# Token sums made in the turned layout, new places for several steps, and the third weight sum of groups 3 and 5 on VectorE

## The chip, the cores and the metric

The kernel runs on all 8 cores of one Trainium2 chip. Each core computes one block of 128 tokens of the result and gets its whole sequence of 512 tokens; cores 0 to 3 work on the first sequence, 4 to 7 on the second. There is no traffic between cores. The metric is the device time of the slowest core in microseconds (us).

## The reference, cut to what matters

Two layers, each a token mixer and a SwiGLU channel mixer, on (1, 512, 1024) inputs in float32:

```
def pool_mixer(h, w_pool, b_pool, scale):      # layer 0
    # for each of 4 windows w, on its 256 columns: mean over the window minus the token itself,
    # then a 256 x 256 product and a bias
    y = concat(groups) * scale
def swiglu_ffn(h, w_gate_up, w_down):
    gu = h @ w_gate_up                          # 1024 x 5632
    return (silu(gu[:, :2816]) * gu[:, 2816:]) @ w_down
x = x + pool_mixer(rms_norm(x, norm_mix[0]), ...)
x = x + swiglu_ffn(rms_norm(x, norm_ffn[0]), ...)
x = x + attention_mixer(rms_norm(x, norm_mix[1]), ...)   # layer 1
x = x + swiglu_ffn(rms_norm(x, norm_ffn[1]), ...)
```

The change touches the start of the program (the pooling mixer) and the first SwiGLU.

## The kernel before, in words

Each engine has its own instruction stream, written out by hand in order; semaphores tie them together. Every large product is made from operands split in a high and a low part: ScalarE copies the high part (`split_hi`, `operand_hi`), VectorE subtracts it for the low part (`split_lo`, `operand_lo`), and TensorE adds three products, high x high, high x low, low x high (`by_part`; the names in the rows are `w_hi`, `w_lo`, `op_hi`, `op_lo`).

**Opening.** TensorE runs `WARM` products on junk, spreads the row `pool_scale` over the partitions (`scale_row`), runs `WARM` again, then makes the band products: for each of 4 token tiles t, 8 products with a band matrix that VectorE has scaled with the norm of the tile (`scaled_band`). ScalarE copies the result (`pooled`), and `pool_out(t)` multiplies it with the pooling weights, which VectorE has scaled in 8 pieces (`scaled_weight`; pieces 4 to 7 belong to the second weight transfer). VectorE then adds x with its bias (`biased(t)`, `mixed(t)`), ScalarE squares, VectorE normalises (`first_norm(t)`), and TensorE turns the tokens (`turn_op(n)`: four 128 x 128 transposes into a bank of PSUM), from where ScalarE and VectorE make the operands' high and low part.

**First SwiGLU.** The gate and up columns are in six groups, group 0 with 256 columns and groups 1 to 5 with 512. Group 0 is made by 8 `plain_step`s of 12 products. Groups 1 to 5 use seven products each instead of eight (`ORDER`: A11, A12, S2, S1, S3, S4, A22), of sums of tokens and of weights. Before, the token sums s_f are made from the normalised tokens `h_f`, S1 and S2 on VectorE (`token_sums`), S3 and S4 on GpSimd, and then turned by TensorE like the tokens: 16 turns in all (`TURNED`), 8 of tokens and 8 of sums, two of the latter between the last plain steps and six between the products of group 1. The weight sums of a group are made in place in the raw buffers: the first on VectorE (`first_sum`), the second, third and last on GpSimd (in group 1 the second on VectorE). A group's unit u is split into one of three ring buffers, for the second product ahead or so; SyncE (SP) issues the loads in program order and waits until the slot of `raw` is free.

The lines of the profile: 581 and 589 are products of split operands, 595 turns, 574 the products of the attention, 601, 605 and 608 the warming and scale products, 621 and 624 the band products, 638 the pooling products; on VectorE 1374 is a weight's low part, 1378 an operand's, 1403 `biased`, 1412 `scaled_weight`, 1440 `first_sum`, 1453 `mixed`, 1460 `first_norm`, 1583 the product of gate and up; on ScalarE 993 is a weight's high part, 1032 the root of the first norms, 1048 `product_copy`; on GpSimd 1865 is the third sum.

## Time and profile before

| | us |
|---|---|
| median of 3 runs | 559.34 |
| the runs | 559.34, 559.33, 589.09 |
| the profiled execution | 559.72 |
| its span, slowest core (6) | 558.1 |
| spans of cores 0 to 7 | 553.8, 555.0, 554.0, 557.7, 555.1, 553.2, 558.1, 555.8 |

The span runs from the first to the last instruction of a core; the execution's own time has some start and end around it. A busy TensorE is one with instructions in it, not one at its peak: matmuls overlap, so the mean length of one is greater than the distance between two. The time between the starts of two rows tells the pace.

### The profile page before, as it was taken

The numbers are of one execution on the slowest core, as the hardware profiler recorded it, in microseconds if no ns is written. First come the engines' busy times: TensorE is split into PE (matmuls) and PEld (weight loads), VectorE is DVE, ScalarE is ACT, GpSimd is POOL, SyncE is SP. The second block draws the span as 40 slices with busy tenths as digits, with TensorE's granted clock in tenths as the row PEclk, the third lists the DMA queues.
The fourth block names the chain that finished last, engine by engine and source line by source line (L and its number), as shares of the span: only waits on it lengthen the run. The fifth ranks groups of instructions, "written<-read, shape, count | busy, mean of one in ns | idle before, by whom it ended". The sixth has DMA issues, their size and how long they took to land.

```text
span 558.1 us, 7909 instructions; the slowest of 8 cores (553.2 to 558.1 us)
## 1 busy us (share of the span) xinstructions
PE 547.1 (98%) x2646; PEld 452.0 (81%) x2646; DVE 402.2 (72%) x401; ACT 277.0 (50%) x330; POOL 85.6 (15%) x45
## 2 busy tenths in 40 slices
PE   8999999999999999999999999999999999999997
PEld 3977788888888788888888788888989887888986
DVE  2589866782767976662467976673799879998985
ACT  4465374232441641521341641563767669778772
POOL 3002450005033330006033330000302000000000
PEclk9999999999999999999999999999999999999999
DMA  7944008251054056430054054463555799999981
GB/s 229 238 156 151 0 2 225 78 174 53 0 150 152 2 153 224 117 111 1 0 156 147 1 155 154 142 190 55 191 182 176 254 253 332 295 332 313 334 312 39
DMA packets 42216, 86.89 MB, mean 156 GB/s; under 512 B 1729, under 2 KB 7489, under 8 KB 42178
## 3 DMA queue, kind: packets, MB, share of 16 engines
q1 hardware_dynamic: 41888, 86.32, 50.3%
q8 instruction: 23, 0.38, 0.3%
q10 hardware_dynamic: 290, 0.07, 0.1%
q14 instruction: 15, 0.12, 0.1%
HBM read 85.86 MB, written 0.52 MB: 155 GB/s over the span
## 4 chain that ended last, share of the span: by engine, by line
PE 88%; DVE 6%; ACT 3%; issue 3%; DVEq 0%; ACTq 0%
PE bank L589 50%; PE bank L581 25%; PE bank L574 5%; PE bank L595 4%; PE bank L621 2%; DVE w_lo L1374 1%; DVE x L1453 1%; PE bank L638 1%; PE bank L605 1%; ACT w_hi L993 1%; PE bank L601 1%; PE bank L608 1%; ACT h_f L1029 1%; DVE wsum L1440 0%; DVE act_lo L1378 0%
## 5 line engine op out<-in xcount | busy, mean ns | idle before, releaser
L1374 DVE TENSOR_TENSOR w_lo<-raw,w_hi 128x2048 fp32r<-128x2048 f32 (+1 forms) x57 | 136.0, 2394 | 43.2 <-ACT w_hi L993 43.0
L993 ACT ACTIVATE w_hi<-raw 128x2048 fp32r<-128x2048 f32 (+1 forms) x58 | 108.9, 1888 | 82.8 <-PE bank L589 82.8
L589 PE MATMUL bank<-w_lo,op_hi 128*128 128x512 f32 x312 | 83.9, 391 | 3.2 <-DVE w_lo L1374 3.2
L581 PE MATMUL bank<-w_hi,op_hi 128*128 128x512 f32 x312 | 85.8, 397 | 0.7 <-ACT p L1048 0.7
L589 PE MATMUL bank<-w_hi,op_lo 128*128 128x512 f32 x312 | 83.8, 390 | 0.9 <-DVE op_lo L1378 0.9
L589 PEld LDWEIGHTS bank<-w_lo,op_hi 128*128 128x128 f32 x312 | 58.3, 188 | 16.6 <-issue 4.4
L589 PEld LDWEIGHTS bank<-w_hi,op_lo 128*128 128x128 f32 x312 | 58.4, 188 | 14.1 <-issue 1.7
L581 PEld LDWEIGHTS bank<-w_hi,op_hi 128*128 128x128 f32 x312 | 56.9, 188 | 12.2 <-issue 1.5
L581 PE MATMUL bank<-w_hi,act_hi 128*128 128x512 f32 x176 | 48.6, 394 | 0.0
L589 PE MATMUL bank<-w_hi,act_lo 128*128 128x512 f32 x176 | 47.8, 389 | 0.0
L589 PE MATMUL bank<-w_lo,act_hi 128*128 128x512 f32 x176 | 47.8, 389 | 0.0
L1374 DVE TENSOR_TENSOR w_lo<-in_op,w_hi 128x2048 fp32r<-128x2048 f32 x18 | 41.0, 2288 | 5.5 <-ACT w_hi L993 5.5
L1854 POOL TENSOR_TENSOR raw<-raw,wsum 128x2048 f32<-128x2048 f32 x4 | 18.5, 4614 | 136.8 <-DVE w_lo L1374 99.3
L1374 DVE TENSOR_TENSOR w_lo<-wsum,w_hi 128x2048 fp32r<-128x2048 f32 x13 | 29.8, 2289 | 13.3 <-ACT w_hi L993 13.3
L589 PEld LDWEIGHTS bank<-w_lo,act_hi 128*128 128x128 f32 x176 | 33.0, 188 | 7.0
L589 PEld LDWEIGHTS bank<-w_hi,act_lo 128*128 128x128 f32 x176 | 33.0, 188 | 7.0
L581 PEld LDWEIGHTS bank<-w_hi,act_hi 128*128 128x128 f32 x176 | 32.4, 188 | 6.2
L993 ACT ACTIVATE w_hi<-in_op 128x2048 fp32r<-128x2048 f32 x18 | 34.3, 1915 | 5.8 <-PE bank L589 5.8
L993 ACT ACTIVATE w_hi<-wsum 128x2048 fp32r<-128x2048 f32 x13 | 24.9, 1914 | 17.2 <-PE bank L589 17.2
L1877 POOL TENSOR_TENSOR wsum<-raw,raw 128x2048 f32<-128x2048 f32 x5 | 23.1, 4616 | 56.3 <-DVE w_lo L1374 56.3
L1124 ACT ACTIVATE p<-p 128x512 f32<-128x512 f32 x10 | 6.3, 632 | 46.5 <-DVE p L1550 46.5
L1865 POOL TENSOR_TENSOR raw<-raw,raw 128x2048 f32<-128x2048 f32 x5 | 23.1, 4630 | 6.4 <-DVE raw L1447 6.4
(215 smaller groups left out, 830.5 us busy)
## 6 DMA issues: line engine op xcount, KB each, us to landing
raw<-w_gu SPq DMA_DIRECT2D x28, 1024.0 KB, 8.5
raw<-w_down SPq DMA_DIRECT2D x14, 1024.0 KB, 10.9
in_op<-w_gu SPq DMA_DIRECT2D x12, 1024.0 KB, 16.6
raw<-w_qkv SPq DMA_DIRECT2D x6, 1024.0 KB, 7.2
in_op<-w_down SPq DMA_DIRECT2D x6, 1024.0 KB, 21.4
raw<-w_o SPq DMA_DIRECT2D x4, 1024.0 KB, 5.2
raw<-w_gu SPq DMA_DIRECT2D x4, 512.0 KB, 15.7
wsum<-w_gu SPq DMA_DIRECT2D x2, 1024.0 KB, 12.3
```

The source lines that it names most:

```text
L574: ins = pe.matmul(out, a[i], w[j], start=bool(start and n == 0), stop=bool(stop and n == 2), skip_group_check=True)
L581: pe.matmul(out, a[0], w[0], start=bool(start), stop=False, skip_group_check=True)
L589: ins = pe.matmul(out, a[i], w[j], start=False, stop=bool(last and stop), skip_group_check=True)
L595: ins = pe.transpose(out[:, blk(c)], src[:, blk(c)], ident[:, :])
L601: pe.matmul(bank[:, 0, :], junk[:, 0:P], junk[:, :], start=True, stop=True)
L621: ins = pe.matmul(bank[:, c, col + lo:col + BAND], rows, win[:, lo:BAND], start=t == 0, stop=t == NT - 1, skip_group_check=True)
L993: nc.scalar.activation(split_tile(u)[0][:, 0:n], source(u)[:, 0:n], ACT.Copy).then_inc(hi_done, 1)
L1124: nc.scalar.activation(p0[j][:, 0:w], p0[j][:, 0:w], ACT.Silu).then_inc(silu_b_done, 1)
L1374: nc.vector.tensor_tensor(lo[:, 0:n], source(u)[:, 0:n], hi[:, 0:n].bitcast(F32), ALU.subtract).then_inc(lo_done, 1)
L1854: nc.gpsimd.tensor_tensor(out=raw[0][:, 0:n], in0=raw[3][:, 0:n], in1=wsum[:, 0:n], op=ALU.subtract).then_inc(sums_done, 1)
L1865: nc.gpsimd.tensor_tensor(out=raw[1][:, 0:n], in0=raw[3][:, 0:n], in1=raw[1][:, 0:n], op=ALU.subtract).then_inc(sums_done, 1)
L1877: nc.gpsimd.tensor_tensor(out=wsum[:, 0:n], in0=raw[2][:, 0:n], in1=raw[0][:, 0:n], op=ALU.subtract).then_inc(sums_done, 1)
```

## The change

What it does:
- TensorE's second run of `WARM` products is taken out, and `WARM` is 10. The scale product takes 128 rows of ones and a `scale_row` tile of 128 partitions that VectorE has set to zero and into whose first partition SP (before: the queue of ScalarE) loads the scale, behind the first two loads of x; SP waits for the zeros.
- The token sums are made in the turned layout. TensorE turns only the 8 token blocks (`turn_op(0)` to `turn_op(7)`); ScalarE copies the turned A11 and A12 blocks from PSUM into `h_f` (`top_turned`); VectorE makes S3 from that copy and the bank of A21, S2 from the bank of A22 and S3, S1 and S4 from S2 and the copies. ScalarE and VectorE take the sums' high and low part from SBUF. GpSimd makes no token sum.
- VectorE's steps `biased`, `split_lo`, `first_sum` and others stand in other places, as do ScalarE's copies.
- The third weight sum of groups 3 and 5 is VectorE's (`third_by_vector`), and ScalarE's `product_copy(g + 1, 0)` of those groups stands one split earlier.

VectorE in the opening, before, from the last four weight scalings on (h_f<-x,bias_b is `biased`, x<-bank,h_f is `mixed`, h_f<-x,stat,gain_b the norm, w_lo_89 the low half of weight unit 0):

```order
L1412 SCALAR_TENSOR_TENSOR pool_wt<-pool_wt,stat,scale_b 128x256 x4
L1403 TENSOR_TENSOR h_f<-x,bias_b 128x1024
L1453 TENSOR_TENSOR x<-bank,h_f 128x1024
L1403 TENSOR_TENSOR h_f<-x,bias_b 128x1024
L1458 RECIPROCAL stat<-stat 128x1
L1460 SCALAR_TENSOR_TENSOR h_f<-x,stat,gain_b 128x1024
L1453 TENSOR_TENSOR x<-bank,h_f 128x1024
L1403 TENSOR_TENSOR h_f<-x,bias_b 128x1024
L1458 RECIPROCAL stat<-stat 128x1
L1460 SCALAR_TENSOR_TENSOR h_f<-x,stat,gain_b 128x1024
L1453 TENSOR_TENSOR x<-bank,h_f 128x1024
L1378 TENSOR_TENSOR op_lo_64<-bank,op_hi_56 128x4x128
```

The same stretch of VectorE in the changed kernel (line numbers are its own):

```order
L1438 SCALAR_TENSOR_TENSOR pool_wt<-pool_wt,stat,scale_b 128x256 x4
L1429 TENSOR_TENSOR h_f<-x,bias_b 128x1024 x3
L1486 TENSOR_TENSOR x<-bank,h_f 128x1024
L1429 TENSOR_TENSOR h_f<-x,bias_b 128x1024
L1491 RECIPROCAL stat<-stat 128x1
L1493 SCALAR_TENSOR_TENSOR h_f<-x,stat,gain_b 128x1024
L1486 TENSOR_TENSOR x<-bank,h_f 128x1024
L1399 TENSOR_TENSOR w_lo_89<-raw_82,w_hi_86 128x2048
L1491 RECIPROCAL stat<-stat 128x1
L1493 SCALAR_TENSOR_TENSOR h_f<-x,stat,gain_b 128x1024
L1486 TENSOR_TENSOR x<-bank,h_f 128x1024
L1403 TENSOR_TENSOR op_lo_64<-bank,op_hi_56 128x4x128
```

Two more `biased` now stand ahead of the first `mixed`, and the low half of unit 0 stands between the second `mixed` and the second norm, where before it came behind the first operand's low half and the last `biased`.

VectorE at the seam of groups 2 and 3, before (up_b<-up_b,p is the last product of group 2; w_lo_89, w_lo_90 and w_lo_91 are the low halves of A12, S2 and S1 of group 3):

```order
L1583 TENSOR_TENSOR up_b_78<-up_b_78,p_0_74 128x512
L1583 TENSOR_TENSOR up_b_79<-up_b_79,p_1_75 128x512
L1378 TENSOR_TENSOR act_lo<-bank,act_hi 128x4x128 x2
L1374 TENSOR_TENSOR w_lo_89<-raw_82,w_hi_86 128x2048
L1374 TENSOR_TENSOR w_lo_90<-raw_80,w_hi_87 128x2048
L1374 TENSOR_TENSOR w_lo_91<-wsum,w_hi_88 128x2048
```

And in the changed kernel:

```order
L1637 TENSOR_TENSOR up_b_78<-up_b_78,p_0_74 128x512
L1637 TENSOR_TENSOR up_b_79<-up_b_79,p_1_75 128x512
L1403 TENSOR_TENSOR act_lo<-bank,act_hi 128x4x128 x2
L1399 TENSOR_TENSOR w_lo_89<-raw_82,w_hi_86 128x2048
L1480 TENSOR_TENSOR raw_81<-raw_83,raw_81 128x2048
L1399 TENSOR_TENSOR w_lo_90<-raw_80,w_hi_87 128x2048
L1399 TENSOR_TENSOR w_lo_91<-wsum,w_hi_88 128x2048
```

The third sum (raw_81) is one more row behind the low half of A12; on GpSimd the row is gone.

The diff, cut to its core:

```diff
-WARM = 8
+WARM = 10
+def third_by_vector(g):
+    return g > 1 and g % 2 == 1
+def pool_sums(g, q):
+    before = sum(2 if v == 1 or third_by_vector(v) else 3 for v in range(1, g))
+    return before + {S2: 1, S3: 1 + (g > 1), A22: 2 if g == 1 or third_by_vector(g) else 3}[q]
...
         def turn_bank(n):
-            return 1 + n if n < 5 else 6 + n % 2
+            return (1, 2, 3, 4, 5, 7, 6, 4)[n]
...
@@ sync
             sp.dma_start(x[:, 0, half(1)], x_in_d[0][:, half(1)]).then_inc(x_in[0], 16)
+            sp.wait_ge(row_cleared, 1)
+            sp.dma_start(scale_row[0:1, :], pool_scale.unsqueeze(0)).then_inc(scale_in, 16)
             for t in range(1, NT):
@@ tensor
-                pe.matmul(bank[:, 6 + h, :], ones_row[:, :], scale_row[:, half(h)], start=True, stop=True
+                pe.matmul(bank[:, 6 + h, :], ones[:, :], scale_row[:, half(h)], start=True, stop=True
                           ).then_inc(scale_spread, 1)
-            for _ in range(WARM):
-                pe.matmul(bank[:, 0, :], junk[:, 0:P], junk[:, :], start=True, stop=True)
             pe.wait_ge(ident_made, 2)
...
                 plain_step(step)
-                turn_op(step + 2)
+                if step < 6:
+                    turn_op(step + 2)
...
-                        elif q in (A11, A12, S2):
-                            for j in range(2):
-                                gate_up(g, q, (j,))
-                                turn_op(10 + 2 * ORDER.index(q) + j)
@@ scalar
-            act.dma_start(scale_row[:, :], pool_scale.unsqueeze(0)).then_inc(scale_in, 16)
             def operand_hi(n):
                 j, i = TURNED[n]
+                if n < 8:
+                    act.wait_ge(op_turned, n + 1)
...
+                    if n < 4:
+                        nc.scalar.activation(top_turned(i, j), bank[:, turn_bank(n), :], ACT.Copy).then_inc(a_copied, 1)
+                    return
+                act.wait_ge({S1: s1_done, S2: s2_done, S3: s3_done, S4: s4_done}[i], j + 1)
...
                         if q == A22:
                             split_hi(u + 2)
+                            if g % 2 == 0:
+                                product_copy(g + 1, 0)
@@ vector
+            nc.vector.memset(scale_row[:, :], 0.0).then_inc(row_cleared, 1)
+            def third_sum(g):
+                n = 4 * GW[g]
+                landed(dve, load_gu(g, 3))
+                dve.wait_ge(t1_done, g)
+                nc.vector.tensor_tensor(raw[1][:, 0:n], raw[3][:, 0:n], raw[1][:, 0:n], ALU.subtract).then_inc(t3_done, 1)
+            def token_sum_3(j):
+                dve.wait_ge(a_copied, j + 1)
+                dve.wait_ge(op_hi_done, 4 + j + 1)
+                nc.vector.tensor_tensor(token_sum(S3, j), top_turned(A11, j), bank[:, turn_bank(4 + j), :], ALU.subtract
+                                        ).then_inc(s3_done, 1)
+            def token_sums_12(j):
+                nc.vector.tensor_tensor(token_sum(S2, j), bank[:, turn_bank(6 + j), :], token_sum(S3, j), ALU.subtract
+                                        ).then_inc(s2_done, 1)
+                nc.vector.tensor_tensor(token_sum(S1, j), token_sum(S2, j), top_turned(A11, j), ALU.add
+                                        ).then_inc(s1_done, 1)
+            def token_sum_4(j):
+                nc.vector.tensor_tensor(token_sum(S4, j), top_turned(A12, j), token_sum(S2, j), ALU.subtract
+                                        ).then_inc(s4_done, 1)
...
                             second_half(g)
                             split_lo(u + 2)
+                            if g + 1 < NG and third_by_vector(g + 1):
+                                third_sum(g + 1)
@@ gpsimd
             def third_sum(g):
+                if third_by_vector(g):
+                    return
                 landed(pool, load_gu(g, 3))
-                if g == 1:
-                    pool.wait_ge(t2_done, 1)
-                    is_split(pool, gu(1, A12))
                 pool.wait_ge(t1_done, g)
...
             def last_sum(g):
-                is_split(pool, gu(g, S1))
+                is_split(pool, gu(g, S3 if g == 1 else S1))
...
-            for j in range(2):
-                nc.gpsimd.tensor_tensor(out=s_f[j][:, 2, :], in0=top[:, 0:T], in1=bot[:, 0:T], op=ALU.subtract
-                nc.gpsimd.tensor_tensor(out=s_f[j][:, 3, :], in0=top[:, T:D], in1=s_f[j][:, 1, :], op=ALU.subtract
```

## Rows read from the trace of the kernel before

**Rows 1.** The page: span, TensorE's busy time, DMA's busy tenths in 40 slices.
```profile
span 558.1 us, 7909 instructions; the slowest of 8 cores (553.2 to 558.1 us)
...
PE 547.1 (98%) x2646; PEld 452.0 (81%) x2646; DVE 402.2 (72%) x401; ACT 277.0 (50%) x330; POOL 85.6 (15%) x45
...
DMA  7944008251054056430054054463555799999981
```

**Rows 2.** TensorE's waits, core 6: line, waited for, us in total, times, longest.
```profile
PE bank L589 <- DVE w_lo L1374: 3.2, 3, 1.3
...
PE bank L589 <- DVE op_lo L1378: 0.9, 2, 0.6
PE bank L581 <- ACT p L1048: 0.7, 2, 0.4
```

**Rows 3.** Timeline, core 6: start, length, engine, line, names, count [idle before].
```profile
9.08 3.59 PE L608 MATMUL bank<-junk 128*128 128x512 bf16 x8
```

**Rows 4.** Timeline, core 6, VectorE's fills and SP's issue of x[1].
```profile
1.83 0.65 DVE L1383 MEMSET inner<- 128x144 f32 x4
...
1.97 0.42 SPq L485 DMA_DIRECT2D x<-x  x1
```

**Rows 5.** Timeline, core 0, TensorE, the second warming run.
```profile
7.60 1.90 PE L608 MATMUL bank<-junk 128*128 128x512 bf16 x8
```

**Rows 6.** Timeline, core 6, VectorE from the second weight transfer on.
```profile
21.10 1.68 DVE L1412 SCALAR_TENSOR_TENSOR pool_wt<-pool_wt,stat,scale_b 128x256 f32<-128x256 f32 x4 [1.79 <-DMA pool_wt<-pool_w]
...
27.17 1.23 DVE L1453 TENSOR_TENSOR x<-bank,h_f 128x1024 f32<-128x1024 f32 x1 [3.26 <-PE bank L638]
...
30.13 0.16 DVE L1458 RECIPROCAL stat<-stat 128x1 f32<-128x1 f32 x1 [0.60 <-ACT stat L1032]
```

**Rows 7.** Groups by line and form, VectorE, 22 to 70 us: busy, mean ns | idle.
```profile
L1374 DVE TENSOR_TENSOR w_lo<-raw,w_hi 128x2048 fp32r<-128x2048 f32 x4 | 9.1, 2286 | 0.6 <-ACT w_hi L993 0.6
L1378 DVE TENSOR_TENSOR op_lo<-bank,op_hi 128x512 fp32r<-128x512 f32 x10 | 6.7, 682 | 0.3 <-ACT op_hi L1042 0.3
L1460 DVE SCALAR_TENSOR_TENSOR h_f<-x,stat,gain_b 128x1024 f32<-128x1024 f32 x4 | 5.1, 1286 | 0.4
L1453 DVE TENSOR_TENSOR x<-bank,h_f 128x1024 f32<-128x1024 f32 x4 | 4.9, 1220 | 3.3 <-PE bank L638 3.3
L1403 DVE TENSOR_TENSOR h_f<-x,bias_b 128x1024 f32<-128x1024 f32 x4 | 4.9, 1216 | 0.0
```

**Rows 8.** Timeline, core 7: the same weight scalings, and A11 of group 1.
```profile
22.19 1.67 DVE L1412 SCALAR_TENSOR_TENSOR pool_wt<-pool_wt,stat,scale_b 128x256 f32<-128x256 f32 x4 [3.73 <-DMA pool_wt<-pool_w]
...
64.44 0.95 PE L581 MATMUL bank<-w_hi,op_hi 128*128 128x512 f32 x3
```

**Rows 9.** Timeline, core 6, TensorE: first plain step, last plain step, A11.
```profile
37.98 1.17 PE L581 MATMUL bank<-w_hi,op_hi 128*128 128x512 f32 x4
...
63.24 1.17 PE L581 MATMUL bank<-w_hi,op_hi 128*128 128x512 f32 x4
...
66.44 1.18 PE L581 MATMUL bank<-w_hi,op_hi 128*128 128x512 f32 x4
```

**Rows 10.** Timeline, core 6, the seam of groups 2 and 3.
```profile
181.66 4.65 POOL L1865 TENSOR_TENSOR raw<-raw,raw 128x2048 f32<-128x2048 f32 x1
...
181.94 5.52 DVE L1583 TENSOR_TENSOR up_b<-up_b,p 128x512 f32<-128x512 f32 x2
...
185.60 1.07 PE L589 MATMUL bank<-w_hi,op_lo 128*128 128x512 f32 x4
...
186.51 1.07 PE L589 MATMUL bank<-w_lo,op_hi 128*128 128x512 f32 x4
...
187.95 1.17 PE L581 MATMUL bank<-w_hi,op_hi 128*128 128x512 f32 x4 [0.38 <-ACT p L1048]
...
188.96 1.07 PE L589 MATMUL bank<-w_hi,op_lo 128*128 128x512 f32 x4
...
191.00 1.17 PE L589 MATMUL bank<-w_lo,op_hi 128*128 128x512 f32 x4 [0.97 <-DVE w_lo L1374]
```

More of the change, by code:

```diff
@@ L404, in weights, with top_turned, token_sum, chunks @@
             return [w[:, 0:n].rearrange("p (k f) -> p k f", f=cols) for w in split_tile(u)]
+        def top_turned(i, j):
+            return h_f[:, j, half(i == A12)]
+        def token_sum(i, j):
+            return s_f[j][:, (S1, S2, S3, S4).index(i), :]
+        def chunks(ap):
+            return ap.rearrange("p (c t) -> p c t", c=4)
         def axis_half(ap, heads, h):
@@ L973, in split_hi @@
                     else:
-                        act.wait_ge(sums_done, 3 * (g - 1) + {S2: 0, S3: 1, A22: 2}[q])
+                        if q == S3 and third_by_vector(g):
+                            act.wait_ge(t3_done, g // 2)
+                        else:
+                            act.wait_ge(sums_done, pool_sums(g, q))
                 elif u < PLAIN:
@@ L1092, in product_silu @@
                 nc.scalar.activation(bank[:, j, 0:w], bank[:, j, 0:w], ACT.Silu).then_inc(silu_a_done, 1)
[L1094 to L1098 removed]
             operand_hi(14)
             operand_hi(15)
+            product_silu(1, 0)
+            product_silu(1, 1)
+            split_hi(6)
             def turned_hi(g, second):
@@ L1111, in after_gate_up @@
                 if q == A11:
-                    for j in range(2):
+                    for j in range(g % 2, 2):
                         product_copy(g, j)
@@ L1473, in operand_lo @@
                 dve.wait_ge(op_hi_done, n + 1)
-                lo_of(op_lo[i][:, :, blk(j)], turned(turn_bank(n), 4), op_hi[i][:, :, blk(j)], op_lo_done)
+                if n < 4:
+                    dve.wait_ge(a_copied, n + 1)
+                src = turned(turn_bank(n), 4) if n < 8 else chunks(token_sum(i, j))
+                lo_of(op_lo[i][:, :, blk(j)], src, op_hi[i][:, :, blk(j)], op_lo_done)
             def top_product(j):
@@ L1489, in bottom_product @@
                                         ).then_inc(bot_done, 1)
+            biased(1)
+            biased(2)
             mixed(0)
-            biased(1)
+            biased(3)
             dve.wait_ge(gain_in, 16)
@@ L1495, in _ @@
             mixed(1)
-            biased(2)
+            split_lo(0)
             first_norm(1)
@@ L1499, in _ @@
             operand_lo(0)
-            biased(3)
-            split_lo(0)
             mixed(3)
```

110 lines of the change are left out of this document (48 added, 62 removed).

## The prediction, made before the change was run

> **What bounds the kernel now.** I read the page first, then TensorE's waits, then the opening on the slowest core (6), the same places on cores 0 and 7, and one group of the first SwiGLU. TensorE is busy 98% of the 558.1 us span [rows 1]. So a microsecond is won only where TensorE waits, where it issues fewer matmuls, or where the opening starts the big products sooner. The waits [rows 2] add up to little: 3.2 us for low halves of weights (3 times), 0.9 us for operand low halves (2 times), 0.7 us for a copy by ScalarE (2 times). They do not hold the opening.
>
> The reader should see two things in the opening. The warming matmuls run at two speeds. On core 6 eight of them take 3.59 us [rows 3], 0.43 us for 512 columns, the 1.2 GHz level, and they begin at 9.08. On core 0 the same eight take 1.90 us, the 2.4 GHz level, and begin at 7.60 [rows 5]. Core 6 lost time there, and it is the slowest core. The second thing is that the pooling weights of the last two windows are scaled by VectorE only after their transfer lands: at 21.10 on core 6 [rows 6], at 22.19 on core 7 [rows 8].
>
> **The sum is made against 558.1 us of span.** The profiled run is 559.72 us in all, 1.6 us more; the median of the runs is 559.34, so the two agree within 0.4 us.
>
> **Opening up to the first plain step.** Call W the start of the last four weight scalings. Now core 6 goes: W = 21.10, first `mixed` 27.17, the reciprocal of the first norm at 30.13, 2.96 us behind it [rows 6], the first plain step at 37.98 [rows 9], the first product of group 1 (A11) at 66.44 [rows 9].
> - Weights and biases after the change: four scalings (1.67, [rows 6]), then three `biased` of 1.22 [rows 7] ahead of `mixed(0)`, where one stood. So `mixed(0)` = W + 1.67 + 3.66 = W + 5.3. TensorE no longer decides this: even if core 6 stays slow, it saves the eight middle warmers (3.59) and pays two more at the start (0.86), so its pooling comes 2.7 us sooner, and `mixed(0)` could be at 24.5 for its sake, before W + 5.3 = 26.4.
> - Call M the start of `mixed(0)`. The reciprocal is at M + 2.96, the first norm ends near M + 4.5 (0.26 for the reciprocal, 1.29 for the norm [rows 7]). Then `mixed(1)` 1.22, the first weight split 2.29, reciprocal and norm 1.55 [rows 7]: the second norm ends at M + 9.55. The turn of its tokens (0.5) stands ahead of the first plain step, so that is at M + 10.0. There the low half of the operand is out at M + 11.4 (`mixed(2)` 1.22, `operand_lo` 0.68 [rows 7]); the four high products need 0.91, so 0.4 us of waiting.
> - From there TensorE runs on. A step with its turn is 66.44 - 63.24 = 3.20 us [rows 9]; four matmuls without one take 0.91 (185.60 to 186.51 [rows 10]), so twelve take 2.73 and one turn is 0.47. Six steps with turns and two without: 19.2 + 5.5 = 24.7. A11 starts at M + 10.0 + 0.4 + 24.7 = M + 35.1 = W + 40.4. The three waits of rows 2 that lie here (1.25 us of the low halves of weights, 0.9 of the operands) are gone in this walk, since the split of unit 0 is moved ahead of `mixed(2)`.
> - W itself. SP now waits for VectorE's `memset` of 1024 columns before it issues the scale row and x[1]. VectorE's four fills of 144 columns take 0.65 from 1.83 [rows 4], so 1024 columns take about 1.1, and x[1] is issued near 4.2 where it was 1.97 [rows 4]: 2.2 us later. The 16 engines are 0.7 and 0.9 busy in the first two slices of 14 us [rows 1], so the transfers queue, and what counts is how long the engines stand idle: nothing, if the first half megabyte still keeps them busy, and 2.2 us at most. I take 0.5, as x[0] is moving during most of the wait.
> - The slowest core is then the one with the latest W: core 7, 22.19 + 0.5 = 22.7, A11 at 63.1. Core 7 now has it at 64.44 [rows 8], core 6 at 66.44. For the slowest core: **3.3 us** gained.
>
> **Group 1.** Six more turns leave (two behind each product of A11, A12 and S2): 6 x 0.47 = **2.8 us**. TensorE no longer turns the sums; VectorE makes all eight from turned banks (8 x 0.68, as `operand_lo` of the same size, 5.5 us), ScalarE copies four banks more, GpSimd makes none. Is VectorE then late? From M + 9.55 it owes, up to the split of unit 3: two `mixed` 2.4, ten `operand_lo` 6.8, three splits 6.9, two norms 3.1, two weight sums 4.6, eight token sums 5.5, three small products 1.3: 30.6 us (durations of [rows 7], a weight sum taken as long as a split). It is through at M + 40.2. TensorE needs that split at A11 + 5.5 + 1.8 = M + 42.4. So 2.2 us of slack if nothing holds VectorE up.
> GpSimd's third sum of group 1 now runs as soon as the first one is made (near M + 22.7, for 4.65 us as in [rows 10]), beside the token sums, and `split_lo(2)` comes up while it runs. Rows 10 show what that does: two VectorE operations of 512 columns on SBUF operands, of the size that takes 0.68 in rows 7, took 5.52 us together while GpSimd's sum ran from 181.66 to 186.31. The new token sums read one operand from PSUM, as does `operand_lo`, and I let them pass. `split_lo(2)` would be held from M + 26.1 to M + 27.4: 1.3 us, and 0.9 us of slack are left. The sum goes by this.
> The Trainium skill says so too (SBUF — State Buffer, section "SBUF: two separate sides"): VectorE with two SBUF inputs and GpSimd share a port pair as an exclusive lock, and the loser waits for the whole instruction. If the 181.94 row were something else, the slack would be 2.2 us and the sum the same; by the rule applied also to the token sums that read SBUF twice (S1, S4), nothing changes, as GpSimd is idle by then.
>
> **Groups 3 and 5.** GpSimd's third sum (4.65 us [rows 10]) is now one of VectorE's (2.29 [rows 7]) after the split of A12. The 5.52 us row becomes 1.4, so the low halves behind it come 4.1 us sooner and the third sum costs 2.3 of that; the split of A12 is through near 187.8, for which TensorE asks at 187.4 + 1.8 = 189.2. ScalarE's copy that A12 waits for moves ahead of a 1.9 us split. Now A12 starts at 187.95, 1.44 after the row before it instead of 0.91, and its low part at 191.00, 2.04 after, instead of 0.91 [rows 10]: 0.53 + 1.13 = 1.66 us, twice: **3.3 us**. Nothing is late next within 2 us: the split of S2 ends near 192.4 and is needed near 196.
>
> **Sum.** 3.3 + 2.8 + 3.3 = 9.4. Span 548.7, with 1.6 around it 550.3, with the median's 0.4 less **about 550.0 us**, 1.7% under 559.34. Two percent is about what a measurement of this kernel can tell from no change, 548.2 us here. Later stages move as a whole: TensorE waits there under 1 us [rows 2].
>
> **Rivals.**
> 1. *More than forecast, under 548.2.* W is set by the transfers, which differ by core: had core 7's landing been like core 6's (21.10), and with no slip of the queue, the latest A11 is 61.5, 1.6 us better: 548.4; with `biased` overlapping as neighbours on VectorE do (0.1 each) 548. For it: rows 6 and 8 differ by 1.1 us without a cause in the kernel. Against: eight cores share the memory and one of them is always last. 18%.
> 2. *VectorE takes the place of the turns.* It has 0.9 us of slack by my walk, in 31 us of work; any lateness beyond goes straight to TensorE in A12, and a queue slip of the full 2.2 us adds 1.7. Both together give back up to 4: 552.5 to 555. For: VectorE takes on eight operations from PSUM and a weight sum ahead of its split. Against: all its inputs come 2 to 4 us before they are needed. 15%.
> 3. *Slower than before: TensorE drops to 1.2 GHz.* The middle warmers go, and the band products of tiles 1 to 3 may find TensorE waiting for x. Half speed makes each stretch twice as long; the slow warmers of rows 3 are that state. Some 20 us of band and pooling products then last 40: 550 + 20, about 570. It decides from 9.4 us of full-speed work done at half speed: from there on the gain is gone. Against: core 0 was at full speed by 7.60 [rows 5], and TensorE has work from 1.9 us on with hardly a pause. 3%. The Trainium skill names this mechanism (TensorE: Matmul & The Clock Gate, section "What's actually happening"): the slow clock is the default and an idle stretch brings it back; by it alone the change could lose the opening. Rows 5 agree with the rule's other half, that steady work lifts the clock.
> 4. *The change doesn't do what it says*: the waits of groups 3 and 5 stay, since another wait ends last there, 3.3 us back, 553.3. Counted with rival 2.
>
> **How the numbers follow.** Forecast 64% (548.2 to 552), rival 1 18%, rivals 2 and 4 15%, rival 3 3%. The range 547.2 to 553.8 leaves out the far ends of 1 and 2 and all of 3, some 15 to 20%; its lower bound is rival 1 with 1 us more for splits that free slots sooner, its upper the sum with the full slip (1.7) and 2 us of lateness. Faster by over 2%: rival 1 and the forecast's edge, 0.21. Slower by over 2% needs rival 3 in full: 0.02. Within: 0.77.
>
> **What would show it.** Right: all cores' first plain step at W + 15 to W + 16, whichever the clock's level before; twelve-matmul periods of 2.73 with no turn from A11 of group 1 on; no wait of TensorE over 0.3 us between 60 and 400 us; GpSimd idle while VectorE multiplies in group 3's start. Wrong: x[1] landing over 1 us later than before; a wait on `op_lo` or `w_lo` between 45 and 75 us; the middle warmers' removal followed by band products at 0.85 us a pair after 14 us.

## The result and the profile after

The changed kernel takes 551.57 us (median of four runs, 550.84 to 552.63), the kernel before 559.5 beside it (four runs). The ratio is 0.9861, 95% interval 0.9839 to 0.9882: 1.4% faster, within 2%. The forecast was 550.0, range 547.2 to 553.8. The profiled execution took 552.63, against 559.72 before: 7.09 us less, and its span is 7.1 us shorter. So the two profiles hold almost the whole difference of the medians (7.9 us). Some executions, whichever the kernel, were disturbed: the cores of one die, or of both, ran at a lower granted clock and took 10 us and more longer (589.09 of the kernel before is one); all ratios leave them out, and so do the times of the experiments below.

The page of the changed kernel: span, busy times, the granted clock in 40 slices, and the chain that ended last, by line.

```profile
span 551.0 us, 7826 instructions; the slowest of 8 cores (544.2 to 551.0 us)
...
PE 540.8 (98%) x2608; PEld 449.9 (82%) x2608; DVE 403.2 (73%) x408; ACT 279.0 (51%) x334; POOL 70.9 (13%) x39
...
PEclk9889999999999999999999999999999999999999
...
PE bank L616 54%; PE bank L608 27%; PE bank L601 5%; PE bank L622 4%; DMA pool_wt<-pool_w 3%; PE bank L663 3%; PE bank L860 1%; ACT pt_hi L1273 0%; DVE pt_lo L1403 0%; SPq L512 0%; DVE v_lo L1731 0%; DVE scale_row L1409 0%; SPq L515 0%; DVE x L1880 0%; DVE inner L1408 0%
```

TensorE is still busy 98%, with 6.3 us less than in [rows 1]. GpSimd has 14.7 us less, VectorE about as much as before. One thing is new in the chain: the transfer of pooling weights, `pool_wt<-pool_w`, has 3% of it.

Two of the cores and their mean granted clock (the columns are named in the first line):

```profile
core: us from the first to the last instruction, mean granted TensorE clock
...
core 4: 544.2 us, clock 1.000
core 5: 551.0 us, clock 0.993
```

Seven cores end between 544.2 and 546.1. One ends 5 us behind them. In the other three runs another core each is last, 1 to 2.5 us behind the next one: 549.5 (core 6, clock 0.994), 549.9 (core 7, 1.000), 549.2 (core 1, 0.993). In the kernel before, the last core ended at 557.3 to 558.2 in every run, mostly with several others (557.7 on core 3, 558.1 on core 6 in the profile).

TensorE's waits on core 5 (line, waited for, us in total, times, longest):

```profile
PE bank L663 <- DVE pool_wt L1438: 2.6, 1, 2.6
...
PE bank L632 <- DMA scale_row<-pool_scale: 1.6, 1, 1.6
```

The waits of [rows 2] are gone, w_lo, op_lo and p alike. What is left lies in the opening, and the largest wait is for pooling weights that land late. VectorE on core 5 (start, length, what it does, and in brackets the idle time before it with what ended it):

```profile
24.78 1.67 DVE L1438 SCALAR_TENSOR_TENSOR pool_wt<-pool_wt,stat,scale_b 128x256 f32<-128x256 f32 x4 [3.51 <-DMA pool_wt<-pool_w]
26.37 3.49 DVE L1429 TENSOR_TENSOR h_f<-x,bias_b 128x1024 f32<-128x1024 f32 x3
29.77 1.22 DVE L1486 TENSOR_TENSOR x<-bank,h_f 128x1024 f32<-128x1024 f32 x1
...
54.24 0.68 DVE L1500 TENSOR_TENSOR s_f<-h_f,bank 128x512 f32<-128x512 f32 x1
...
56.88 3.75 DVE L1399 TENSOR_TENSOR w_lo<-raw,w_hi 128x2048 fp32r<-128x2048 f32 x1
```

W, the start of the last four weight scalings, is 24.78 here, where the forecast had 22.7 for the last core. `mixed(0)` follows at W + 5.0. The three `biased` cost 3.49 together. In the same stretch the granted clock of core 5 falls, from 24.8 to 31.6 (stretch, its length, TensorE's busy time with its matmuls, clock, DMA share, GB/s; the other engines stand between):

```profile
22.00:24.00 2.00, 0.81 (x4) 0.34 (x2) 0.00 (x0) 1.54 (x5) 0.00 (x0) 1.00 0.91 176
24.00:26.00 2.00, 0.59 (x2) 0.53 (x3) 1.22 (x4) 0.00 (x0) 0.00 (x0) 0.69 0.91 219
26.00:28.00 2.00, 2.00 (x6) 1.64 (x5) 2.00 (x4) 0.00 (x0) 0.00 (x0) 0.50 0.94 268
...
32.00:34.00 2.00, 2.00 (x11) 1.77 (x10) 0.99 (x3) 1.91 (x4) 0.00 (x0) 1.00 1.02 372
```

The clock goes down at the end of the wait of 2.6 us (22.81 to 25.41), and behind it TensorE makes 6 pooling matmuls in 2 us instead of 11: 1.2 GHz instead of 2.4. And TensorE itself on core 5:

```profile
41.42 1.18 PE L608 MATMUL bank<-w_hi,op_hi 128*128 128x512 f32 x4
...
63.49 1.07 PE L608 MATMUL bank<-w_hi,op_hi 128*128 128x512 f32 x4
...
66.21 1.07 PE L608 MATMUL bank<-w_hi,op_hi 128*128 128x512 f32 x4
...
68.93 1.07 PE L608 MATMUL bank<-w_hi,op_hi 128*128 128x512 f32 x4
...
85.26 0.60 PE L622 MATMUL bank<-ident,up_a 128*128 128x128 f32 x4
...
177.81 1.03 PE L622 MATMUL bank<-ident,up_a 128*128 128x128 f32 x8
...
186.85 1.07 PE L608 MATMUL bank<-w_hi,op_hi 128*128 128x512 f32 x4
...
188.67 1.08 PE L616 MATMUL bank<-w_lo,op_hi 128*128 128x512 f32 x4
189.58 1.04 PE L622 MATMUL bank<-ident,up_b 128*128 128x128 f32 x8
```

The first plain step is at 41.42, the last at 63.49, and A11 at 66.21, only 0.2 us sooner than in [rows 9]. Behind it a period of twelve matmuls takes 2.72 (66.21 to 68.93), with no turn in it. At the seam, A12 at 186.85 and its last part at 188.67 are 1.82 apart, where [rows 10] had 3.05 (187.95 to 191.00). The rows of the kernel before for the same turns, core 6:

```profile
88.51 0.60 PE L595 MATMUL bank<-ident,up_a 128*128 128x128 f32 x4
...
181.06 1.04 PE L595 MATMUL bank<-ident,up_a 128*128 128x128 f32 x8
...
194.76 1.03 PE L595 MATMUL bank<-ident,up_b 128*128 128x128 f32 x8
```

Where the time came from, slowest core against slowest core:

| stretch | before, core 6 | after, core 5 | gained | forecast |
|---|---|---|---|---|
| start to A11 of group 1 | 66.44 [rows 9] | 66.21 | 0.2 | 3.3 |
| A11 to the first turn of `up_a` | 22.07 | 19.05 | 3.0 | 2.8 |
| the seam, `up_a` to `up_b`, group 3 | 13.70 | 11.77 | 1.9 | 1.66 |
| the same at the seam of group 5 | 13.70 | 11.78 | 1.9 | 1.66 |
| A11 to the end, in all | 491.7 | 484.8 | 6.9 | 6.1 |

The stretch from A11 to the end is 484.6 to 484.8 us on every core of the profile. So the last core's end tells its A11: in the four runs of the change it is late by the opening alone, at about 66.2, 64.7, 65.1 and 64.4 us. In the kernel before it was 65.6 to 66.5. That is worked out (span less 484.8 or 491.7) for all but the profiled runs.

### The profile page after: what moved, and what is told of

Its sections match the earlier page's. It is cut to its first block, busy times and chain, and to the rows that moved or that the text cites. A ratio compares the mean times of both kernels' runs of the same rounds, so it can differ in the third digit from the quotient of the medians.

```text
span 551.0 us, 7826 instructions; the slowest of 8 cores (544.2 to 551.0 us)
## 1 busy us (share of the span) xinstructions
PE 540.8 (98%) x2608; PEld 449.9 (82%) x2608; DVE 403.2 (73%) x408; ACT 279.0 (51%) x334; POOL 70.9 (13%) x39
## 4 chain that ended last, share of the span: by engine, by line
PE 93%; DMA 3%; DVE 2%; SPq 1%; issue 1%; ACT 1%; DVEq 0%; ACTq 0%
PE bank L616 54%; PE bank L608 27%; PE bank L601 5%; PE bank L622 4%; DMA pool_wt<-pool_w 3%; PE bank L663 3%; PE bank L860 1%; ACT pt_hi L1273 0%; DVE pt_lo L1403 0%; SPq L512 0%; DVE v_lo L1731 0%; DVE scale_row L1409 0%; SPq L515 0%; DVE x L1880 0%; DVE inner L1408 0%
## 5 line engine op out<-in xcount | busy, mean ns | idle before, releaser
L1399 DVE TENSOR_TENSOR w_lo<-raw,w_hi 128x2048 fp32r<-128x2048 f32 (+1 forms) x57 | 138.8, 2440 | 42.0 <-ACT w_hi L1009 41.8
L608 PEld LDWEIGHTS bank<-w_hi,act_hi 128*128 128x128 f32 x176 | 32.4, 188 | 6.2
L608 PE MATMUL bank<-w_hi,h2t_hi 128*128 128x512 f32 (+1 forms) x92 | 23.1, 376 | 0.0
## 6 DMA issues: line engine op xcount, KB each, us to landing
in_op<-w_down SPq DMA_DIRECT2D x6, 1024.0 KB, 21.1
```

The source lines that it names most:

```text
L608: pe.matmul(out, a[0], w[0], start=bool(start), stop=False, skip_group_check=True)
L1399: nc.vector.tensor_tensor(lo[:, 0:n], source(u)[:, 0:n], hi[:, 0:n].bitcast(F32), ALU.subtract).then_inc(lo_done, 1)
```

## The experiments

Each kernel is told as an edit of the change (or of before), with what was expected of it. Ratios are to the kernel before; the change itself has 0.9861 (0.9839 to 0.9882). Of the kernels below only old_opening_weights_first, bias_behind_first and more_warmers lie clear of the change's interval, and among all those from 0.9806 to 0.9834 no difference is shown.

**1. The seam alone, on the kernel before.** VectorE's third sum for groups 3 and 5 and the earlier `product_copy`, nothing else.

```
+                            if g % 2 == 0:
+                                product_copy(g + 1, 0)
+                            if g + 1 < NG and third_by_vector(g + 1):
+                                third_sum(g + 1)
```

> The kernel before with the seam's change alone: VectorE makes the third weight sum of groups 3 and 5, and ScalarE's copy for A12 stands one split earlier. Theory: the two waits of TensorE at the start of groups 3 and 5 go and nothing takes their place, 1.66 to 1.9 us each, so 3.3 to 3.8 us faster than before, 555.5 to 556.2; VectorE's two products of gate and up at the seam take 1.4 us together and not 5.5. Rival: the gain came from the opening's new order and the seam alone gives less than 1 us.

Measured: 556.12 us (555.56 to 556.35), ratio 0.9938 (0.9923 to 0.9954), about 3.5 us. Of TensorE's waits of [rows 2] two of the three for w_lo are gone on core 6, and both for ScalarE's copy; the 0.9 for op_lo stays, as it belongs to the opening. The seam, from the turns of `up_a` to those of `up_b`, takes 11.80 us on core 0 instead of 13.70. It is worth what its term said and a little more, alone as well as with the rest.

**2. The change without the third sum on VectorE.**

```
 def third_by_vector(g):
-    return g > 1 and g % 2 == 1
+    return False
```

> The changed kernel with the third weight sum of groups 3 and 5 back on GpSimd, the copy's new place kept. Theory (port held by GpSimd): the 5.5 us row at the seam returns, TensorE waits again for the low half of A12 there, about 1.1 us in each of the two groups, 2.2 to 2.8 us slower than the changed kernel, about 554. Rival (the place of ScalarE's copy was the cause): no more than 0.3 us slower.

Measured: 553.18 us (552.65 to 554.76), ratio 0.9892 (0.9874 to 0.991). TensorE's waits, core 0, and the seam on core 4:

```profile
PE bank L616 <- DVE w_lo L1399: 2.4, 2, 1.2
```

```profile
176.04 4.63 POOL L1920 TENSOR_TENSOR raw<-raw,raw 128x2048 f32<-128x2048 f32 x1
...
176.32 5.50 DVE L1637 TENSOR_TENSOR up_b<-up_b,p 128x512 f32<-128x512 f32 x2
...
185.37 1.16 PE L616 MATMUL bank<-w_lo,op_hi 128*128 128x512 f32 x4 [1.25 <-DVE w_lo L1399]
```

The picture of [rows 10] is back: two products of VectorE stand 5.50 us beside GpSimd's sum, and TensorE waits for w_lo. The wait for the copy isn't. From A11 to the end core 0 takes 488.4 us (60.3 to 548.7), against 484.6 on core 0 of the change, 3.8 us, more than the 2.2 to 2.8 expected. Each of the two seams takes 13.68 us on core 0, where the kernel before had 13.70: the copy's earlier place by itself gives next to nothing, as TensorE then waits 1.25 us for w_lo where it was 0.97 [rows 10]. What the copy's place is worth beside VectorE's third sum no run shows. The medians differ by 1.6 only, since the last core's A11 came at 63.85 here and at 66.21 in the change's profile. Already here the opening decides as much as the edit, and it differs from run to run.

**3. The change with the opening of before**: scale row of one partition on ScalarE's queue, no `memset`, `WARM` 8 twice. VectorE's new order stays.

```
-WARM = 10
+WARM = 8
-            sp.wait_ge(row_cleared, 1)
-            sp.dma_start(scale_row[0:1, :], pool_scale.unsqueeze(0)).then_inc(scale_in, 16)
+            for _ in range(WARM):
+                pe.matmul(bank[:, 0, :], junk[:, 0:P], junk[:, :], start=True, stop=True)
+            act.dma_start(scale_row[:, :], pool_scale.unsqueeze(0)).then_inc(scale_in, 16)
-            nc.vector.memset(scale_row[:, :], 0.0).then_inc(row_cleared, 1)
```

> The changed kernel with the opening of before: one-partition scale row loaded by ScalarE's queue, no wait of SP, two runs of 8 warmers; the order of VectorE behind it stays the new one. Theory (the scaling of the last weights, W, sets the first plain step on every core, W + 15.3): cores whose warmers are slow no longer stand out, x[1] is issued 2 us earlier, W is up to 2 us earlier, and as TensorE comes to the pooling later it waits less for the weights; 549 to 551.5, no slower than the changed kernel. Rival (the new opening is what won): 3 to 4 us slower, 555, with the slow-warmer cores last.

Measured: 549.79 us (549.1 to 550.65), ratio 0.9827 (0.9812 to 0.9843). The old opening is not slower; it is, if anything, faster. Cores 4 and 6 warm at 1.2 GHz as in [rows 3] (core 4: the eight from 9.08 take 3.59), so their `mixed(0)` is at 27.3 and 26.7, as late as in the kernel before; but A11 is 35.6 us behind it where it was 39.27 behind (27.17 to 66.44 [rows 6, 9]). So **on those cores 3.6 us were gained without taking any warmer out.** All of it lies behind the first plain step, which is 10.8 us behind `mixed(0)` in both. Some 0.9 us are two turns: the last two plain steps have none behind them, and take 2.83 and 2.72 us from start to start (63.49 to 66.21 above) where one with its turn takes 3.20 (63.24 to 66.44 [rows 9]). The rest, 2.8 us, are the three waits for w_lo and op_lo that are gone, 1.25, 0.26 and 0.60 us of idleness and what each costs around it. No run separates the two; the split is read from the starts of the steps. Cores 1 and 2 have W at 22.79 and 23.48 and wait 2.4 and 2.6 us for the pooling weights. Here no core's clock falls (core 2, TensorE alone):

```profile
22.00:24.00 2.00, 0.00 (x0) 1.00 0.92 233
24.00:26.00 2.00, 1.90 (x9) 1.00 0.99 274
```

**4. The scale row on ScalarE's queue, SP without its wait.**

```
-            sp.wait_ge(row_cleared, 1)
-            sp.dma_start(scale_row[0:1, :], pool_scale.unsqueeze(0)).then_inc(scale_in, 16)
+            act.wait_ge(row_cleared, 1)
+            act.dma_start(scale_row[0:1, :], pool_scale.unsqueeze(0)).then_inc(scale_in, 16)
```

> The changed kernel with the scale row loaded by ScalarE's queue behind its two other loads, so that SP waits for nothing and issues x[1] at 1.97 us where it is 4.0 now. Theory A (SP's wait shifts the transfers): W earlier by 0.5 to 2 us on all cores, 549.5 to 551. Theory B (the memory's sharing among cores sets W of the last core, the shift is hidden in the queue): W spreads as now, time within 0.5 us of the changed kernel. Either way a core whose TensorE waits over 2 us for the scaled weights may fall to a granted clock of 0.5 and lose a further 5 us of pooling products.

Measured: 553.77 us (551.87 to 554.55), ratio 0.9886 (0.9864 to 0.9909). Neither theory had this. x[1] is issued at 1.98 again. The scale row is issued at 3.66, as in the change (3.65), but x[1] and x[2] are now ahead of it, and it lands later: TensorE waits 2.1 to 5.2 us for it on all eight cores, and on all eight the clock falls to about 0.50, on core 4 for some 14 us:

```profile
10.29 3.75 PE L630 MATMUL bank<-scale_row,ones 128*128 128x512 f32 x4 [4.02 <-DMA scale_row<-pool_scale]
```

```profile
12.00:14.00 2.00, 2.00 (x4) 0.50 1.07 398
16.00:18.00 2.00, 2.00 (x12) 0.50 0.82 211
```

`mixed(0)` is as late as 32.4, though W is 17.9 to 21.7: here TensorE sets the opening. So in the change SP's wait keeps x[1] behind the row. And it costs W little: without it the middle of the eight W is 20.9, with it 20.6.

**5. The wait for the pooling weights filled with junk.** Eight bf16 products ahead of the wait for the third window's weights, for the first tile.

```
+                            if g == 2 and c == 0:
+                                for _ in range(8):
+                                    pe.matmul(bank[:, 2, :], junk[:, 0:P], junk[:, :], start=True, stop=True)
```

> The changed kernel with eight bf16 products on junk put ahead of TensorE's wait for the scaled weights of the third window, so that TensorE idles 1.7 us less there (0.22 us each at full clock). Theory (idle at that wait brings the granted clock down to 0.5 on the last core and costs it what the pooling products lose): no core shows 0.5 after 20 us, the last core is W-bound only, 1 us faster than the changed kernel in the mean, 550.3 to 551; on the other cores nothing is lost, as VectorE's chain from W is longer than TensorE's. Rival (the drop is no matter of idling there): as the changed kernel or up to 1.7 us slower, with 0.5 on one core as before.

Measured: 549.17 and 550.22, ratio 0.9824 (0.9804 to 0.9843). TensorE and the clock on core 7, whose W is 22.55:

```profile
20.30 1.89 PE L663 MATMUL bank<-junk 128*128 128x512 bf16 x8
23.18 4.12 PE L666 MATMUL bank<-pool_wt,pooled 128*128 128x256 f32 x18 [0.98 <-DVE pool_wt L1441]
```

```profile
22.00:24.00 2.00, 1.02 (x5) 1.00 0.99 300
24.00:26.00 2.00, 2.00 (x11) 1.00 0.95 289
```

The clock stays, and A11 is W + 40.3 on the last core (62.89). In experiment 2 a core with W 22.46 and no junk waited 2.14 us and fell. On the cores whose weights are early the junk costs something: with W at 18.6 to 19.8 (cores 2, 4 and 6) A11 is at W + 40.85 to 40.9. No W over 22.55 came up in this profile, so part of the 1.9 us that this kernel is ahead of the change is the transfers' luck.

**6. The pooling weights made late, without and with the fill.** The second transfer of pooling weights is issued behind the first two loads of `w_gu`, which move up from where they stood; then the same with 24 junk products.

```
+                if i == 1:
+                    load_first(0)
+                    load_first(1)
```

> The changed kernel with the second transfer of the pooling weights moved behind the first two weight loads of the first SwiGLU, so that every core's TensorE waits 3 to 6 us for the scaled weights. Theory: all or nearly all cores drop to a granted clock of 0.5 for several us behind that wait, and the first plain step is later than W + 15.3 by what the pooling products lose; W is 3 to 5 us later than in the changed kernel; in all 6 to 10 us slower, 558 to 562. Rival (the half clock has another cause than that wait): W later, no or one core at 0.5, 555 to 556.

> The kernel with the late weight transfer and, ahead of TensorE's wait for the scaled weights, 24 bf16 products on junk (5.2 us at full clock). Theory (idling at that wait is what brings the half clock): W as late as without them, 21.5 to 26, but no core at 0.5 behind it although the same matmuls wait for the same data, and the first plain step at W + 15.3 on every core; latest A11 at W + 40.4, about 66, so 0.5 us faster than the late transfer alone on cores with the same W and up to 1 us in the time. Rival (the half clock has another cause, as the transfers or the other cores): cores at 0.5 as before.

Measured: weights_late 554.44 and 555.36, ratio 0.9917 (0.9897 to 0.9937); weights_late_fill 553.3, in one run. The late weights cost some 3 us beside the change, not the 6 to 10 expected. Without the fill, six cores wait 2.7 to 6.1 us and fall to 0.50 (core 0, first fence, 6.0 us of wait); the two that wait 1.8 and 2.2 do not. With it no core falls there, although W is 26.73 on core 7 (second fence).

```profile
24.00:26.00 2.00, 0.00 (x0) 0.50 1.00 199
26.00:28.00 2.00, 1.58 (x4) 0.50 0.96 269
```

```profile
26.00:28.00 2.00, 0.64 (x3) 1.00 1.14 266
28.00:30.00 2.00, 2.00 (x11) 1.00 0.84 210
```

This prices both terms. A11 is W + 40.3 or 40.4 on three of the six cores that fell, and W + 40.8, 41.2 and 41.4 on the others: half speed behind this wait costs 0 to 1.1 us, the rest is hidden under VectorE's work. W itself counts in full: W of 25 to 26.7 gives A11 of 65 to 67.

**7. The pooling weights ahead of the bias**, in the change's opening and in the old one.

```
-                if i == 0:
-                    sp.dma_start(bias_b[:, :], pool_b.unsqueeze(0).broadcast_to([P, D])).then_inc(bias_in, 16)
+            sp.dma_start(bias_b[:, :], pool_b.unsqueeze(0).broadcast_to([P, D])).then_inc(bias_in, 16)
```

VectorE's scaling of the bias goes behind the eight weight scalings with it.

> The changed kernel with the second transfer of the pooling weights moved ahead of the bias's, and VectorE's bias scaling behind the eight weight scalings. Theory (on each core TensorE's wait for the scaled weights sets off the half clock, and VectorE's chain from W on sets the first plain step): W comes 1.5 to 2.5 us sooner, TensorE waits under 1 us, no core drops to a granted clock of 0.5, but one more operation of 1.2 us now stands between W and mixed(0), so the first plain step is at W + 16.5; slowest core 1 to 3 us faster, 548.5 to 550.5. Rival (W is spread by the memory, whatever the order): within 0.5 us of the changed kernel.

> The opening of before together with the new order behind it and with the second weight transfer ahead of the bias's. Theory: no wait of SP, no wait of TensorE for weights; cores with slow warmers become the last ones, pooling starts at 22.5 there, first plain step near 37.8, A11 near 62.7: 548.8, at least 0.5 us faster than the old opening with the new order alone (549.8). Rival: the slow-warmer cores are already as late, so no gain, 549.8.

Measured: weights_first 549.54, 549.86 and 551.33, ratio 0.9834 (0.9817 to 0.985); old_opening_weights_first 549.25 us (549.1 to 550.47), ratio 0.9821 (0.9806 to 0.9835). W is 17.3 to 18.2 in the first, 6.6 us and more earlier than the last one of the change. `mixed(0)` is still at 24.4 to 25.9. VectorE, core 6 of weights_first:

```profile
16.64 3.25 DVE L1437 SCALAR_TENSOR_TENSOR pool_wt<-pool_wt,stat,scale_b 128x256 f32<-128x256 f32 x8
21.01 1.23 DVE L1454 TENSOR_TENSOR bias_b<-bias_b,scale_b 128x1024 f32<-128x1024 f32 x1 [1.13 <-DMA bias_b<-pool_b]
22.41 3.50 DVE L1428 TENSOR_TENSOR h_f<-x,bias_b 128x1024 f32<-128x1024 f32 x3 [0.17 <-DVE bias_b L1454]
```

The bias took the weights' place: it lands last now, and its product and the three `biased` follow. In the old opening the last core is then one that warms at 1.2 GHz (core 7: `mixed(0)` 27.18, A11 62.8). The half microsecond that this was to win over the old opening alone is 0.5 by the medians, and their intervals overlap: not shown.

**8. The `biased` of tiles 1, 2 and 3 behind `mixed(0)`, behind `mixed(1)` and behind the first operand's low half**, with the fill of 5 and with the order of transfers of 7.

```
-            biased(1)
-            biased(2)
             mixed(0)
-            biased(3)
+            biased(1)
...
             mixed(1)
+            biased(2)
...
             mixed(2)
...
+            biased(3)
```

> The changed kernel with the eight products on junk ahead of the wait, and with the biases of tiles 1 and 2 put behind the first mixed sum, of tile 3 behind the first operand's low half. Theory (VectorE's chain from the scaled weights to the second norm sets the first plain step): mixed(0) at W + 2.9 where it is W + 5.0, one bias of 1.2 us comes into the chain behind it, so the first plain step at W + 14.1 where it is W + 15.3; no 0.5 on any core; 1 us faster than the junk products alone (549.7): 548.7. Rival: VectorE has 2 us less slack ahead of A12 and the microsecond comes back as waits on op_lo: 549.7 or more.

> The changed kernel with the second weight transfer ahead of the bias's, and the biases of tiles 1, 2 and 3 in their later places; no junk products. There mixed(0) was set by the landing of the bias, then its scaling and three biases (5 us). Theory: with one bias left ahead of it, mixed(0) is 2.4 us sooner unless TensorE's first pooling tile (pooling start + 4.3, about 22.8) ends last; the first plain step 1.2 us sooner, 548.5, and no core at 0.5. Rival (the lateness comes back on op_lo or w_lo between the first plain step and A12): as with the transfers' order alone, 550.

Measured: bias_behind_fill 549.77 and 551.04, a microsecond and more above the 548.7 expected; bias_behind_first **548.55 us** (548.44 to 549.13), ratio 0.9806 (0.9791 to 0.9822). In the first, on the cores where W decides (1, 2, 6), `mixed(0)` is at W + 3.3 instead of W + 5.0, but A11 only at W + 39.8 instead of 40.35. Core 6:

```profile
26.00 1.23 DVE L1489 TENSOR_TENSOR x<-bank,h_f 128x1024 f32<-128x1024 f32 x1 [0.51 <-DVE h_f L1432]
27.14 1.22 DVE L1432 TENSOR_TENSOR h_f<-x,bias_b 128x1024 f32<-128x1024 f32 x1
29.27 0.17 DVE L1494 RECIPROCAL stat<-stat 128x1 f32<-128x1 f32 x1 [0.91 <-ACT stat L1050]
```

`biased(1)` lies in VectorE's wait for ScalarE's root, so it costs nothing; `biased(2)` stands in the way of the second norm, 1.1 us. Of 1.7 us won, 0.55 are left. In bias_behind_first the last core is set by TensorE's pooling and no longer by W or the bias: all cores but one have A11 by 61.74, and core 1, whose clock fell behind a wait of 2.4 us for the scale row, has it at 62.85.

**9. Four more junk products at the start of that kernel** (`WARM` 14 instead of 10).

> bias_behind_first with 14 matmuls of junk at the start instead of 10. In bias_behind_first the granted clock fell to 0.52 and 0.51 on cores 1 and 3 at 9 to 13 us, behind waits for the scale row of 2.4 and 1.9 us; on the cores with waits of 0.6 and 0.9 us it stayed. Theory (the wait itself brings the fall, whichever transfer it is for): four more junk products take 0.9 us of the wait, waits stay at 1.5 us or less, no core falls behind the scale row, every core's mixed(0) lies under 26 us, the last core's span is near 546.7 where it was 547.5 in the profile, and the time is 548.2. Rival (the clock in the opening comes and goes by itself, as it did in the kernel before): cores fall as before, the last span is 547.5 and the time 548.6 or, since the other cores start their bands 0.9 us later, up to 549.4. By both the ratio to the kernel before lies between 0.979 and 0.982.

Measured: 548.24 to 549.82 us, ratio 0.9807 (0.9794 to 0.982): no gain. The falls behind the scale row are gone, as the theory of the wait had it (no wait for it over 0.3 us, the scale products 1.88 to 1.96 us long and the clock 1.00 from 6 to 16 us on all cores). But the last span is 548.1, not 546.7. On cores 0 and 2 the clock fell later, behind the wait for the second norm, and on core 3 the first norm waited for its gains (below, TensorE of core 0, then VectorE of core 3):

```profile
36.83 0.95 PE L621 MATMUL bank<-ident,h_f 128*128 128x128 f32 x4 [1.94 <-DVE h_f L1492]
37.44 2.06 PE L607 MATMUL bank<-w_hi,op_hi 128*128 128x512 f32 x4
```

```profile
28.65 0.16 DVE L1490 RECIPROCAL stat<-stat 128x1 f32<-128x1 f32 x1 [2.25 <-DMA gain_b<-norm_ffn]
```

The next ones to be late are the second norm, with `biased(2)` in front of it (TensorE waits up to 1.9 us, in the change at most 0.7), and the transfer of the gains. Cores 3, 5 and 7 waited 1.8 to 1.9 us at the same place and kept their clock. Here a fall is dearer than behind the pooling weights, as TensorE itself sets the pace from there on: A11 of core 0 is 37.84 behind `mixed(0)`, of core 5, which waited as long and did not fall, 36.49.

## Why the prediction was right, and where it was not

The time lies within the range and 1.6 us above the forecast. By its steps:

- **A11 = W + 40.4**: right, with two small errors that cancel. It is W + 40.35 on five cores of the change, W + 40.45 on core 7 and W + 40.55 on core 4; `mixed(0)` is W + 5.0 (forecast 5.3: three `biased` take 3.49, not 3.66), the first plain step another 10.25 behind it (forecast 10.0), at W + 15.3. Core 5 had W + 41.4 and its first plain step at W + 16.6, for the reason below.
- **The last core's W, taken as 22.7: this is the step that failed.** It measured 24.78 in the profile, 2.1 us more. The estimate took core 7's landing in one execution and added half a microsecond for SP's wait. But the landing belongs to no core. The last W of a profile was 24.78 on core 5 of the change, 23.48 on core 2 (old_opening), 23.5 on core 4 (third_gpsimd), 23.77 on core 1 (bias_behind_fill), 22.55 on core 7 (fill_wait), and the maximum over eight cores is what the time takes. SP's wait hardly explains it: x[1] was issued at 4.00, near the forecast, and the second weight transfer at 7.3 to 8.0, where before it was 5.9 to 8.0; but the middle of the eight W is 20.6 after and 20.8 before, and the old opening has late ones as well.
- **The cost of the fallen clock on that core was left out of the sum**: 1.0 us (A11 at W + 41.4). The two together are the 3.1 us by which A11, 66.21, missed 63.1.
- **Group 1**: forecast 2.8, measured 3.0. Twelve matmuls take 2.72 from A11 on (66.21 to 68.93). VectorE was in time everywhere. `split_lo(2)` was held beside GpSimd's sum, 3.75 us instead of 2.29 (56.88): the 1.3 us of the walk measured 1.46. The token sums that read a bank of PSUM passed beside the same sum (54.24, 0.68), as they were let to. GpSimd on core 5:

```profile
53.88 4.60 POOL L1920 TENSOR_TENSOR raw<-raw,raw 128x2048 f32<-128x2048 f32 x1 [46.93 <-DVE wsum L1466]
```

- **Groups 3 and 5**: forecast 1.66 each, measured 1.9 each; the sign and the place were right, and experiments 1 and 2 bear it out. Taking the third sum back loses 3.8 of the 3.9 us; the earlier copy without it gave next to nothing, and the third sum without the earlier copy was not run.
- **The gain of the opening, 3.3 us for the slowest core**: 0.2 in the profile, about 1.3 to 2 in the other runs. It is a bet on transfers as soon as TensorE's slow warmers no longer decide. And the removal of the middle warmers, which the text put first, wins nothing that can be seen: experiment 3 keeps them and loses nothing, as the waits that VectorE's new order takes away and the two turns fewer bring A11 3.6 us closer to `mixed(0)`. Those two terms stood in the prediction's walk (the three waits of [rows 2], six steps with turns and two without) and were right.

The errors have both signs: 3.1 us too much hope for A11, 0.8 too little for the rest, 2.3 us of span. That the range held is in part luck. Its upper end was added up from a slip of the queue and a late VectorE, and neither came; what used up that room was a late landing and the clock.

The rivals. The first (a lucky W) would have needed the last W at 21.1; the four profiles with the change's opening and its order of transfers had 22.55, 23.5, 23.77 and 24.78. The second (VectorE late, queue slip) did not happen: no wait between 45 and 75 us. The third, the clock, did happen, in small: TensorE fell to 1.2 GHz, on the core that mattered. It did not fall where the text looked, in the band products, but at the wait for the pooling weights. Its price was mis-sized twenty times over. The text had 20 us of band and pooling products that last twice as long. Measured, the fall lasted 6.8 us here and 3 to 8 us at the same wait in experiments 2 and 6, and most of it lies under VectorE's chain: 0 to 1.1 us are left (experiment 6). The Trainium skill (TensorE: Matmul & The Clock Gate, section "What's actually happening") has the idle stretch as the cause; by that rule filling the wait keeps the clock, and experiments 5, 6 and 9 agree, each at its place. The fourth was not so: the waits of groups 3 and 5 are gone.

That filling alone wins the 1.9 us between the change and fill_wait is not shown: their intervals just touch (0.9839 and 0.9843), and W came earlier in the second. The 1.0 us that the fall cost core 5 is the most that it could have won there.

## What to carry to other kernels

When a chain hangs on a transfer, the time of a kernel on eight cores is that of the latest landing among them, which one profile's cores only sample: take the latest landing of all cores and add its spread between runs, not the one core's value. After the slow engine is cured, look for what is late next before counting the gain; here it was the weights, then the bias, then the scale row and the clock, then the second norm and the gains, each within 1 to 2 us of the one before. Two sums of 4.6 us each, on an engine off the path, were worth 1.9 us each because of whom they held up, not because of how long they took.

## What the runs showed of the hardware that was not expected

- **Whether a wait brings the clock down is not told by its length alone.** Waits of 2.1, 2.4, 2.6, 2.7 and 2.8 us for the pooling weights did so in the new opening, of 2.4 and 1.9 us for the scale row (experiment 8) and twice of 1.9 for the norm (experiment 9); waits of 1.8 and 2.2 for the weights did not, nor six of 1.8 to 1.9 for the norm (experiments 8 and 9; on two cores of experiment 9 the same 1.94 us brought the fall and did not), nor did 2.4 us on core 7 of the kernel before, nor 2.4 and 2.6 with the old opening. What TensorE did before differs (with the old opening it has the second run of warmers behind it), but no run here isolates that. The Trainium skill (TensorE: Matmul & The Clock Gate, section "What's actually happening") says that what watches the activity runs on its own and isn't started by the kernel, so that the moment of a wait would count beside its length. That fits the mixed list, but nothing here tests it; it stays open.
- **A small transfer lands late when large ones were issued before it, on whichever queue**: the scale row, 4 KB, issued at 3.66 from ScalarE's queue with x[1] and x[2] issued before it from SP's, kept TensorE 2.1 to 5.2 us; issued at 3.65 behind the two halves of x[0] alone it kept it 1.6 us at most in the change (core 5), and up to 2.4 in experiment 8.
- **The same transfer, at the same place, lands up to 6 us apart between cores**: W, which waited for it on every core, from 19.09 to 24.78 in one execution of the change.
- **VectorE beside GpSimd's sum**: two products with both operands in SBUF took 5.52 us together [rows 10], and 5.50 when the sum came back (experiment 2); a token sum with one operand in PSUM, of the same 512 columns, took 0.68 beside it.
- **The granted clock told nothing of the warming up**: on core 6 of the kernel before it stands at 1.00 from 2 to 12 us, while the eight warmers take 3.59 us [rows 3] and not 1.90 [rows 5]. There the lengths of the products tell the level.
